# Memory attention's value products as three products of split operands

**Profile.** One profiled execution on the slowest core, in us unless ns is written; L12 is line 12 of the kernel. 1 busy time (PEld: TensorE's weight loads), 2 busy tenths in 40 slices (PEclk: granted clock), 3 DMA queues, 4 the chain that ended last, 5 costly groups with the idle time before them and its releaser, 6 DMA issues.

```text
span 926.6 us, 19117 instructions
## 1 busy us (share of the span) xinstructions
PE 913.5 (99%) x6977; PEld 856.0 (92%) x6977; DVE 657.0 (71%) x1117; ACT 533.0 (58%) x905; POOL 125.1 (14%) x121
## 2 busy tenths in 40 slices
PE   7999999999999999999999999999999999999997
PEld 7998889998999998889999999999999998888886
DVE  4888867554899997447877777766578476767743
ACT  6768576545777665436444444444454567666543
POOL 2200011000065566000111111101010000000000
PEclk9999999999999999999999999999999999999999
DMA  8843334435345555652555555554455444444561
GB/s 290 286 168 127 125 99 168 167 114 181 134 163 199 191 199 190 219 184 97 195 178 171 177 177 176 172 198 180 138 203 183 160 157 137 161 160 164 178 199 50
DMA packets 45075, 157.91 MB, mean 170 GB/s; under 512 B 6067, under 2 KB 7219, under 8 KB 44764
## 3 DMA queue, kind: packets, MB, share of 16 engines
q1 hardware_dynamic: 44524, 155.56, 49.0%
q0 software_dynamic: 496, 1.59, 0.6%
HBM read 156.06 MB, written 1.06 MB: 170 GB/s over the span
## 4 chain that ended last, share of the span: by engine, by line
PE 93%; DVE 4%; ACT 2%; issue 1%; DMA 1%; SPq 0%; DVEq 0%; ACTq 0%
PE acc L1272 13%; PE acc L1274 13%; PE acc L1273 13%; PE scores L1272 6%; PE scores L1274 5%; PE scores L1273 5%; PE acc L1227 4%; PE acc L1225 4%; PE acc L1226 4%; PE scores L1227 2%; PE scores L1225 2%; PE scores L1226 2%; PE outs L1226 2%; PE outs L1227 2%; PE outs L1225 2%; PE acc L1347 1%
## 5 line engine op out<-in xcount | busy, mean ns | idle before, releaser
L1826 DVE TENSOR_TENSOR w_lo<-raw,w_hi 128x1024 fp32r<-128x1024 f32 x288 | 354.4, 1236 | 100.0 <-ACT w_hi L628 99.5
L628 ACT ACTIVATE w_hi<-raw 128x1024 fp32r<-128x1024 f32 x288 | 302.3, 1056 | 151.8 <-PE acc L1274 64.8
L1272 PE MATMUL acc<-XH,w_hi 128*128 128x256 f32 (+1 forms) x624 | 178.3, 286 | 0.8 <-DVE XL L1932 0.8
L1273 PE MATMUL acc<-XL,w_hi 128*128 128x256 f32 (+1 forms) x624 | 175.9, 282 | 0.0
L1274 PE MATMUL acc<-XH,w_lo 128*128 128x256 f32 (+1 forms) x624 | 175.9, 282 | 0.0
L1272 PEld LDWEIGHTS acc<-XH,w_hi 128*128 128x128 f32 x624 | 117.5, 188 | 3.2 <-issue 2.7
L1272 PE MATMUL scores<-XH,w_hi 128*128 128x272 f32 (+1 forms) x424 | 120.2, 283 | 0.0
L1274 PE MATMUL scores<-XH,w_lo 128*128 128x272 f32 (+1 forms) x424 | 119.7, 282 | 0.0
L1273 PE MATMUL scores<-XL,w_hi 128*128 128x272 f32 (+1 forms) x424 | 119.7, 282 | 0.0
L1273 PEld LDWEIGHTS acc<-XL,w_hi 128*128 128x128 f32 x624 | 117.5, 188 | 0.1
L1274 PEld LDWEIGHTS acc<-XH,w_lo 128*128 128x128 f32 x624 | 117.4, 188 | 0.0
(11 more groups left out here) (533 smaller groups left out, 1778.8 us busy)
## 6 DMA issues: line engine op xcount, KB each, us to landing
raw<-weights SPq DMA_DIRECT2D x288, 512.0 KB, 3.3
cst<-params SPq DMA_DIRECT2D x1, 1080.5 KB, 8.8
XR<-x_t SPq DMA_DIRECT2D x2, 512.0 KB, 6.5
Y<-mem_t SPq DMA_DIRECT2D x1, 1024.0 KB, 7.9
AR<-bias_rows POOLq DMA_DIRECT2D x4, 256.0 KB, 6.0
out<-AR SPq DMA_DIRECT2D x2, 512.0 KB, 2.7
AR<-final_gain POOLq DMA_DIRECT2D x1, 512.0 KB, 7.5
cst<-params SPq DMA_DIRECT2D x1, 114.5 KB, 3.8
```

The source lines that it names most:

```text
L628: nc.scalar.activation(w_hi[:, n % SLOTS, :], raw[:, n % SLOTS, :], ACT.Copy).then_inc(hi_ready, 1)
L1272: nc.tensor.matmul(o, wh, h, start=start, stop=False)
L1273: nc.tensor.matmul(o, wh, l, start=False, stop=False)
L1826: V.tensor_tensor(w_lo[:, s, :], raw[:, s, :], w_hi[:, s, :].bitcast(F32), ALU.subtract).then_inc(lo_ready, 1)
```

**Timings so far.**

- time, median of 3 runs: 928.23 us (928.05 to 928.91)
- profiled execution: 928.3 us, its span 926.6 us
- TensorE (PE) busy: 913.5 us, 99%
- VectorE (DVE) busy: 657.0 us, 71%
- ScalarE (ACT) busy: 533.0 us, 58%
- granted TensorE clock, mean: 0.999
- the chain that ended last: PE 93%, DVE 4%, ACT 2%
- value products, head 0: start to the start of the next work: 185.03 to 186.67 us
- the same of head 1: 197.68 to 199.40 us
- the same of heads 2 and 3 together: 205.75 to 209.24 us
- F32R products 128x256 in `mq` 7, start to start: 187.10, 187.22, 187.34 us
- `mv2` 2 and 3, start of the last product: 205.19 us

**Computes.**

```python
MEM_LEN = 256
MEM_HEADS = 4
MEM_HEAD_DIM = D_MODEL // MEM_HEADS
...
    q = (h @ wq).reshape(B, S, MEM_HEADS, MEM_HEAD_DIM)
    k = (mem_n @ wk).reshape(B, M, MEM_HEADS, MEM_HEAD_DIM)
    v = (mem_n @ wv).reshape(B, M, MEM_HEADS, MEM_HEAD_DIM)
    s = jnp.einsum('bshd,bmhd->bhsm', q, k).astype(F32) * (MEM_HEAD_DIM ** -0.5)
```

**Patch.** The values and the transposed probabilities are each split into a high and a low F32R part, kept in the upper part of `AH` and `AL`. ScalarE's copies now write the high parts. VectorE makes the low parts with two new functions, `values_rest` and `probs_rest`. `m_pv` becomes three F32R products for each F32 product of before and waits for the low part of the probabilities (`m_pl`); the accumulator of the values is freed by `values_rest` and no longer by ScalarE's copy.

```diff
-        VM = ar(0, KT, 2, P)
...
+        VH, VL = upper(AH, 0, KT, 2, P), upper(AL, 0, KT, 2, P)
+        PTH, PTL = upper(AH, 2048, 2, 2, S), upper(AL, 2048, 2, 2, S)
...
-        PTm = ar(3072, 2, 2, S)
...
-                freed(nc.scalar.activation(VM[:, 2 * h:2 * h + 2, :, :].rearrange("p r b c -> p b r c"),
-                                           acc(t)[:, :].rearrange("p (b r c) -> p b r c", b=2, r=2), ACT.Copy), t)
+                nc.scalar.activation(VH[:, 2 * h:2 * h + 2, :, :].rearrange("p r b c -> p b r c"),
+                                     acc(t)[:, :].rearrange("p (b r c) -> p b r c", b=2, r=2), ACT.Copy).then_inc(m_vh, 1)
...
-                nc.scalar.activation(PTm[:, h % 2, :, :], PTB[:, (h % 2) * 512:(h % 2) * 512 + 512].rearrange("p (m t) -> p m t", m=2),
+                nc.scalar.activation(PTH[:, h % 2, :, :], PTB[:, (h % 2) * 512:(h % 2) * 512 + 512].rearrange("p (m t) -> p m t", m=2),
...
             def m_turn(h):
                 pe.wait_ge(m_probs, h + 1)
                 if h >= 2:
-                    pe.wait_ge(m_copied, h - 1)
+                    pe.wait_ge(m_pl, h - 1)
...
             def m_pv(h):
-                pe.wait_ge(m_copied, h + 1)
+                pe.wait_ge(m_pl, h + 1)
...
-                        last = nc.tensor.matmul(OB[h % 2][:, v * S:(v + 1) * S], VM[:, 2 * h + v, m, :], PTm[:, h % 2, m, :],
-                                                start=(m == 0), stop=(m == 1))
+                        vh, vl = VH[:, 2 * h + v, m, :], VL[:, 2 * h + v, m, :]
+                        nc.tensor.matmul(o, vh, PTH[:, h % 2, m, :], start=(m == 0), stop=False)
+                        nc.tensor.matmul(o, vh, PTL[:, h % 2, m, :], start=False, stop=False)
+                        last = nc.tensor.matmul(o, vl, PTH[:, h % 2, m, :], start=False, stop=(m == 1))
...
+            def values_rest(h):
+
+                t = TILE[("mv", "mv2")[h // 2]] + h % 2
+                dve.wait_ge(m_vh, h + 1)
+                freed(V.tensor_tensor(VL[:, 2 * h:2 * h + 2, :, :].rearrange("p r b c -> p b r c"),
+                                      acc(t)[:, :].rearrange("p (b r c) -> p b r c", b=2, r=2),
+                                      VH[:, 2 * h:2 * h + 2, :, :].rearrange("p r b c -> p b r c").bitcast(F32), ALU.subtract), t)
+
             ahead(CHUNK["mv"] + 2)
+            values_rest(0)
             invert_root(NORM_X1, S)
+            values_rest(1)
             ahead(CHUNK["mv"] + 3)
             wait_rstd(dve, NORM_X1)
...
+            def probs_rest(h):
+                dve.wait_ge(m_copied, h + 1)
+                if h >= 2:
+                    dve.wait_ge(m_outs, h - 1)
+                V.tensor_tensor(PTL[:, h % 2, :, :], PTB[:, (h % 2) * 512:(h % 2) * 512 + 512].rearrange("p (m t) -> p m t", m=2),
+                                PTH[:, h % 2, :, :].bitcast(F32), ALU.subtract).then_inc(m_pl, 1)
...
                 if m in (4, 6):
                     m_normalise((m - 4) // 2)
+                if m == 6:
+                    probs_rest(0)
             m_maximum(2)
             m_normalise(2)
             m_lo(0)
+            probs_rest(1)
             ahead(CHUNK["mv2"])
             m_maximum(3)
             m_normalise(3)
+            values_rest(2)
             m_lo(1)
-            for c in range(1, 4):
-                ahead(CHUNK["mv2"] + c)
+            ahead(CHUNK["mv2"] + 1)
+            ahead(CHUNK["mv2"] + 2)
+            probs_rest(2)
+            values_rest(3)
+            ahead(CHUNK["mv2"] + 3)
+            probs_rest(3)
             m_lo(2)
             m_lo(3)
```

More of the change, by code:

```diff
@@ L241, in build, with upper @@
         qM = ar(4608, KT, S)
+        def upper(part, at, *dims):
+            v = part[:, 2112 + at:2112 + at + dims[0] * dims[1] * dims[2]]
+            return v.rearrange("p (a b c) -> p a b c", a=dims[0], b=dims[1])
+        VH, VL = upper(AH, 0, KT, 2, P), upper(AL, 0, KT, 2, P)
+        PTH, PTL = upper(AH, 2048, 2, 2, S), upper(AL, 2048, 2, 2, S)
         Em = ar(2048, 2, 2, S)
-        PTm = ar(3072, 2, 2, S)
         Gt = ar(0, 2, S)
@@ L363, in build @@
             sem("scores"), sem("max_ready"), sem("exped"), sem("probs"), sem("turned"), sem("copied"), sem("outs"))
+        m_vh, m_pl = sem("m_vh"), sem("m_pl")
         m_scores, m_max, m_exped, m_probs, m_turned, m_copied, m_outs = (
@@ L1617, in m_pv @@
                 for v in range(2):
+                    o = OB[h % 2][:, v * S:(v + 1) * S]
                     for m in range(2):
-                        last = nc.tensor.matmul(OB[h % 2][:, v * S:(v + 1) * S], VM[:, 2 * h + v, m, :], PTm[:, h % 2, m, :],
-                                                start=(m == 0), stop=(m == 1))
+                        vh, vl = VH[:, 2 * h + v, m, :], VL[:, 2 * h + v, m, :]
+                        nc.tensor.matmul(o, vh, PTH[:, h % 2, m, :], start=(m == 0), stop=False)
+                        nc.tensor.matmul(o, vh, PTL[:, h % 2, m, :], start=False, stop=False)
+                        last = nc.tensor.matmul(o, vl, PTH[:, h % 2, m, :], start=False, stop=(m == 1))
                 last.then_inc(m_outs, 1)
```

**Predicted.** TensorE was taken to bound the stretch from query products to output products. Waits of 1.65 + 2.2 + 1.7 us, less 1.2 and 0.3 us saved, made about +4.1 us: 932.3 us, between 930.6 and 933.5.

**After the run.** Change in run time: +0.63%.

The changed kernel takes 933.91 us (median of 6, 932.56 to 938.83) against 928.25 us before (median of 6, 927.93 to 928.91): ratio 1.0063, 95% interval 1.005 to 1.0075, slower by 0.63%. The profiled execution took 932.69 us, 4.4 us more than the 928.3 us of before.

A forecast was written before the change was run, and what follows sets the result against it.

The forecast's parts named there:

- Slower, by three waits: TensorE waits for late VectorE subtractions: 1.65 us before query chunk 0, 2.2 at head 0's products, 1.7 for head 3's low part.
- The other five subtractions early enough: Of VectorE's eight added subtractions of about 0.69 us, five find VectorE early enough, so only three come late for TensorE.
- Nothing gives the time back: Behind this stretch everything waits only for TensorE, so the sum of about +4.1 us should reach the end whole.
- What TensorE saves: Value products of four heads: 48 F32R products, 5.65 us for 6.85, save 1.2 us, plus 0.3 without alternating forms.
- A wait charged at its length alone: The three TensorE waits entered the sum as 1.65, 2.2 and 1.7 us, with no further loss after them.

**Why the prediction missed its range, and what it had right.**

The main cause of the slowdown is that TensorE, which bounds the kernel, waits three times for a new subtraction of VectorE: 2.0 us until the accumulator of head 0's values is free, 2.2 us for the low part of head 0's probabilities, 1.6 us for that of head 3's, 5.8 us in all, of which the cheaper products give back about 1.1 us. With the same eight subtractions placed earlier in VectorE's order, and two copies of ScalarE with them, the kernel takes 928.19 us against 928.78 us of the kernel before on the same chip (ratio 0.9991, interval 0.9977 to 1.0006): the whole cost lay in where they stood.

The prediction added three waits of 1.65, 2.2 and 1.7 us, took off 1.5 us that TensorE saves, and came to 932.3 us, between 930.6 and 933.5; the median was 933.91 us. The way and the mechanism were right. What failed is the size of the sum, in two steps: the saving was put too high, and a wait was charged at its length alone, with nothing for what an execution can lose after it.

- **Slower, by three waits: right.** The trace has waits of 1.99, 2.19 and 1.64 us on these three subtractions; the first one is 1.7 us in the four other profiles of kernels that keep it. In the changed kernel the low part of head 0's probabilities ends at 188.18 + 0.69 = 188.87 us and the products start at 188.92; the profile shows no other product of TensorE in between. (The weight pass that the prediction let end at 159.87 us ends at 158.66 + 1.23 = 159.89 us; nothing hangs on that.)
- **The other five subtractions early enough: right.** No wait of TensorE in the changed kernel names them.
- **Nothing gives the time back: right.** The stage from the norm's statistics to the first output product is 51.41 us before. In the changed kernel it is 56.1 us with the second wait filled by idle products, and 57.52 us in a profile with a fall of the clock, less that fall (1.6 us) 55.9 us. Moving only the second subtraction gives 53.75 us, only the third 54.64 us, only the first 56.03 us with a fall, or 54.4 without it; all three 50.57 us. Removals of about 2.3, 1.4 and 1.6 us make 5.3 us, against 56.0 - 50.57 = 5.4 us: the waits add up. The first profile of the change, at 56.66 us, is longer than these by half a microsecond, 0.3 of it in the first wait. What follows the stage takes 717.0 to 717.6 us in all eight profiles, 717.3 before, so nothing behind it gives the time back either.
- **What TensorE saves: mis-sized.** The prediction took 48 products at 0.118 us for 6.85 us of plain F32 products, 1.2 us saved, and 0.3 us where the two forms no longer alternate. The four blocks take 1.54, 1.44, 1.5 and 1.54 us, 6.0 us: the first product of a block that follows F32 work or a wait takes about 0.2 us in place of 0.12. So 0.8 us is saved in the blocks. With all three subtractions moved the whole stage is 0.84 us shorter than before, with 0.3 us of the third wait still in it: about 1.1 us, not 1.5. The stage of the change at whole clock is then longer by 56.0 - 51.4 = 4.6 us, against 4.1 us in the sum.
- **A wait charged at its length alone: the missing term.** The eleven executions of the changed kernel, six measured first and five later, fall into two groups. Six with a mean granted clock of 0.998 or more took 932.53 to 933.45 us (median 932.86 us, 4.6 us above the kernel before); five with 0.997 or less took 934.37 us or more (median 934.57 us). Three of these five are among the first six and put their median above 933.5 us; two are among the later five, whose median of 933.08 us lies inside the range. One profile of the change shows what such an execution can lose: after the second wait the granted clock falls from 1.00 to 0.50, that is from 2.4 to 1.2 GHz, and the work from head 0's value products to the next transposes takes 5.86 us in place of 4.28, 1.6 us more. A mean clock of 0.997 or less stood in 14 of the 35 executions of the kernels that keep this wait unfilled, and in 1 of 29 of those that move or fill it. It is a sign of a fall and no proof, because the mean also counts the end of the span, where no product runs: in the profile of the change without a fall the clock is at 0.50 from 928 us on. The Trainium skill, "TensorE: Matmul & The Clock Gate", section "What's actually happening", says that the throttled state is the default and that activity releases it. The traces agree: 0.50 after the wait where the clock fell, and 1.00 again once the products had gone on without a pause.
- **What stays open.** That falls after the second wait make the whole difference between the two groups is not shown: only one of those five executions was profiled. With this wait filled by idle products four of five executions took 932.89 to 933.29 us, like the unfilled ones of a higher clock, but one took 934.64 us with a mean clock of 0.999, and the kernel before has one of 934.49 us with 0.999 among its 35. Another part of the spread lies at the start of the program: in the profile of the kernel with only the third subtraction moved 2.1 us are lost there, because the first large products come every 0.21 us in place of 0.13. Why is not known.

**What to carry to other kernels.**

Splitting an operand adds a pass on an engine that runs its own program in order; its length (0.69 us) matters less than what stands ahead of it there. The Trainium skill, "TensorE: Matmul & The Clock Gate", section "Architectural detail: the array is 16× 32×32, not 1× 128×128", has the queues of ScalarE and VectorE as strictly first in, first out. The trace agrees: the input of a 0.69 us pass was ready at 186.06 + 0.58 = 186.64 us, and it started at 188.18 us, behind a weight pass of 1.23 us and a normalising of 0.74 us, while TensorE waited 2.2 us for it. So find, for each new pass, who waits for its result, and place it ahead of work that has time. If a buffer's last reader changes engine, its release moves to that engine's order as well. And where runs differ by a microsecond or two, compare the executions one by one with their clocks before you read a median of five.

**What the runs showed of the hardware.**

In two of the four profiles with a pause of TensorE of 2.1 to 2.2 us amid dense work the granted clock fell to 0.50 some 1.2 to 1.3 us after the products had begun again (worked out from the means of the windows); in the other two it stayed at 1.00 throughout the stage. With the same 2.19 us wait one profile of the change has the fall and the other has not. None of the four profiles in which this pause is missing or filled has such a fall. While the clock was down the 128x256 F32R products came every 0.21 us in place of 0.12, and the fall cost 1.6 us, nearly three quarters of the pause.

An F32R product that follows F32 work or a wait holds up the next one by 0.2 to 0.3 us in place of 0.12 us (188.92 to 189.15 us after a wait in the changed kernel, 185.80 to 186.09 us behind F32 products with the subtractions moved). With twelve products to a block that took about a third of the gain that the products alone promised.
